# Sixteen experts: split fp32r weight halves replaced by plain fp32 weights in the two column halves of TensorE

### Which function is being tuned?

```
logits = u @ w_router                     # 512 tokens, 16 experts
aff = softmax(logits)
g, idx = top_k(aff.T, 64)                 # each expert takes its 64 best tokens
xin = u[idx]                              # 64 x 1024 for each expert
eo = (silu(xin @ w_gate[e]) * (xin @ w_up[e])) @ w_down[e]     # three 1024 x 1024 matrices
out = zeros.at[idx].add(eo * g)           # rows added back, then x + out
```

### Which lines change?

Expert tiles are no longer split. `chunk` uses the raw fp32 tile: row block c = 0 goes to PSUM partitions 0 to 63 and row block c = 1 to partitions 64 to 127, each with a 64-column stationary operand, so even and odd row blocks add up in the two column halves of the array. The fold, which was there before, now adds even and odd instead of high and low.

```diff
 def expert_tiles(w, e):
-                 ("vv", "vg", "vg", "gg")[s]) for s in range(4)]
+    return [Tile(w[e, s * 256:(s + 1) * 256, :].rearrange("(k p) n -> p k n", p=P), [P, 2, 1024], None)
+            for s in range(4)]
...
+        split = [x for x in freed if x.lo]
...
+        last = split[-NB:]
         for x in self.all:
             while not slots:
                 y = freed.pop(0)
+                slots.append((y.slot, y))
+                if y in last:
+                    slots.append((NS + y.high, y))
+                if y is self.out2[1][1]:
+                    slots += [(NS + NB, y), (NS + NB + 1, y)]
                 if y is self.router[0]:
-                    slots += [(7, None), (8, None)]
+                    slots.append((NS + NB + 2, None))
...
             def gather(e0, s):
+                b = take("ga", e0, s, of=side)
+                for d in (2 * s, 2 * s + 1):
+                    for us in (uh, ul):
                         for i in range(4):
                             r = e.matmul(b[:, (d % 2) * 256:(d % 2 + 1) * 256], us[:, i, d * P:(d + 1) * P], OH[:, i, :],
+                                         start=i == 0 and us is uh, stop=i == 3 and us is ul)
...
             def chunk(name, ex, s, act):
-                for c in range(2):
-                    p.wait_ge("lo", x.n, c)
-                    for v in (x.h, x.l):
-                        for n in range(2):
-                            r = e.matmul(ps[name, ex, n][:, :], act(2 * s + c), v[:, c, n * 512:(n + 1) * 512],
-                                         start=2 * s + c == 0 and v is x.h, stop=2 * s + c == 7 and v is x.l)
+                p.wait_ge("w", x.n)
+
+                for n in range(2):
+                    for c in range(2):
+                        r = e.matmul(ps[name, ex, n][64 * c:64 * c + 64, :], act(2 * s + c), x.raw[:, c, n * 512:(n + 1) * 512],
+                                     start=s == 0, stop=s == 3)
...
             def fold(ex):
+                if ex > 1:
+                    a.wait_ge("chunk", "down", ex - 2, 3)
+                a.wait_ge("mm", "fo", ex, 0)
+                act(HS[ex % 2], view(ps["fo", ex, 0][:, :], 8, 64), ACT.Silu, "ev", "fo", ex, 0)
...
-                tt(hs[:, :, 1, :], view(HT, 8, 64), hs[:, :, 0, :].bitcast(F), ALU.subtract, "hs", ex)
+                tt(hs, view(ps["fo", ex, 1][:, :], 8, 64), hs, ALU.mult, "ev", "fo", ex, 1)
+                v.also("hs", ex)
```

More of the change, by code:

```diff
@@ L165, in place @@
         slots, highs = [(s, None) for s in range(NS)], [(h, None) for h in range(NB)]
-        waits, freed2 = [x for x in self.all if x.lo], [x for x in freed if x.lo]
-        grown = False
+        split = [x for x in freed if x.lo]
+        queue = split[:]
+        for x in (x for x in self.all if x.lo):
+            while not highs:
+                y = queue.pop(0)
+                highs.append((y.high, y))
+            x.high, x.high_before = highs.pop(0)
+        last = split[-NB:]
         for x in self.all:
@@ L236, in program @@
             sem(f"in_x{i}")
-        for i in range(9):
+        for i in range(NS + NB + 3):
             sem(f"slot{i}")
@@ L387, in program @@
         gc = A(16)
-        assert top[0] <= mark_e + 1024 + 8192
-        HS = A(1024, (8, 2, 64), R)
-        XI = place(BASE, 4096, (8, 4, 2, 64), R)
+        HS = [A(512, (8, 64)) for _ in range(2)]
+        XI = place(BASE, 2048, (8, 4, 64))
         GU = A(2048, (2, 1024))
@@ L413, in sync @@
                     s.wait_ge("used", x.before.n)
[L414 to L417, removed]
+                elif x.slot >= NS:
+                    s.wait_ge_all("router")
                 loads[x.slot] += 16
@@ L908, in gather @@
                     p.wait_ge("ul", i)
-                for y, us in ((0, uh), (1, ul)):
-                    b = take("ga", e0, s, y, of=side)
-                    for d in (2 * s, 2 * s + 1):
+                b = take("ga", e0, s, of=side)
+                for d in (2 * s, 2 * s + 1):
+                    for us in (uh, ul):
                         for i in range(4):
                             r = e.matmul(b[:, (d % 2) * 256:(d % 2 + 1) * 256], us[:, i, d * P:(d + 1) * P], OH[:, i, :],
-                                         start=i == 0, stop=i == 3)
-                    r.then_inc(*p.step("mm", "ga", e0, s, y))
+                                         start=i == 0 and us is uh, stop=i == 3 and us is ul)
+                r.then_inc(*p.step("mm", "ga", e0, s))
             def chunk(name, ex, s, act):
@@ L999, in tensor @@
                             fill(left.pop(0))
-                hs = HS if ex < 15 else XI[:, :, 0, :, :]
                 p.wait_ge("hs", ex)
                 for s in range(4):
-                    chunk("down", ex, s, lambda k: hs[:, k, :, :])
+                    chunk("down", ex, s, lambda k: HS[ex % 2][:, k, :])
                     if ex == 14 and s == 1:
@@ L1484, in fold @@
             def fold(ex):
[L1485 to L1494, removed]
+                if ex > 1:
+                    a.wait_ge("chunk", "down", ex - 2, 3)
+                a.wait_ge("mm", "fo", ex, 0)
+                act(HS[ex % 2], view(ps["fo", ex, 0][:, :], 8, 64), ACT.Silu, "ev", "fo", ex, 0)
             for s in range(4):
                 gather(0, s)
[L1498 to L1501, removed]
+            fill(("turn", 0, 0, 0))
             gu_out("gate", 0)
@@ L1521, in scalar @@
                     for s in range(4):
-                        after(w.ex["w_up", 15][s])
                         if left:
@@ L1525, in scalar @@
                     gu_out("up", 15)
[L1526 to L1531, removed]
+                    fold(15)
                 for task in left:
@@ L1537, in scalar @@
                         a.wait_ge("mm", "sc", y, 3, 1)
[L1538 to L1541, removed]
                     c = slice(n * 512, (n + 1) * 512)
-                    a.wait_ge("down", ex, 3, 1)
+                    a.wait_ge("chunk", "down", ex, 3)
                     a.wait_ge("ev", "gc", ex)
@@ L2278, in vector @@
             spread(0)
-            for s in range(4):
-                after(w.ex["w_gate", 0][s])
-                if s < 2:
-                    fill((("turn", "weigh")[s], 0, 0, 0))
+            fill(("weigh", 0, 0, 0))
             gu_out("gate", 0)
@@ L2430, in gpsimd @@
             g.mark("router")
-            after(w.router[0])
-            for s in range(4):
-                after(w.ex["w_gate", 0][s])
-            for ex in range(16):
-                if ex < 15:
-                    after(*w.ex["w_up", ex], *w.ex["w_gate", ex + 1])
-                if ex == 14:
-                    after(*w.ex["w_up", 15])
-                after(*w.ex["w_down", ex])
         block = ctx.enter_context(nc.Block())
```

82 lines of the change are left out of this document (23 added, 59 removed).

### What does the profiler show before the change?

One profiled execution on the slowest core, in us unless ns is written; L12 is line 12 of the kernel. 1 busy time (PEld: TensorE's weight loads), 2 busy tenths in 40 slices (PEclk: granted clock), 3 DMA queues, 4 the chain that ended last, 5 costly groups with the idle time before them and its releaser, 6 DMA issues.

```text
span 2043.3 us, 19503 instructions
## 1 busy us (share of the span) xinstructions
PE 1727.7 (85%) x7726; PEld 1354.8 (66%) x7726; DVE 1230.3 (60%) x1363; ACT 891.7 (44%) x1323; POOL 989.5 (48%) x378
## 2 busy tenths in 40 slices
PE   8995788999999989787988998477887887788786
PEld 6863357788888765646757886356776666677675
DVE  6554552340143246757883124688878988897887
ACT  6546233331232232111363234366556665556563
POOL 2410013344444323314403443488777878787785
PEclk9998799999999989888999999688988988898998
DMA  6201002223323211003101233368777877778773
GB/s 231 78 31 42 0 1 83 78 87 104 103 67 102 85 70 42 21 21 103 62 1 63 83 116 103 136 238 305 260 274 288 294 266 283 266 269 300 286 280 121
DMA packets 111705, 288.25 MB, mean 141 GB/s; under 512 B 4733, under 2 KB 42877, under 8 KB 111294
## 3 DMA queue, kind: packets, MB, share of 16 engines
q1 hardware_dynamic: 111326, 286.94, 39.8%
q10 hardware_dynamic: 288, 0.07, 0.0%
HBM read 284.89 MB, written 2.10 MB: 140 GB/s over the span
## 4 chain that ended last, share of the span: by engine, by line
PE 56%; DVE 29%; ACT 8%; issue 5%; POOL 2%; DMA 0%; DVEq 0%; ACTq 0%; POOLq 0%
DVE m L1553 21%; PE bank L446 11%; PE bank L447 11%; PE bank L448 11%; PE bank L926 6%; ACT m L1031 5%; DVE m L1562 3%; PE bank L746 3%; PE bank L452 2%; ACT m L1028 2%; PE bank L960 2%; PE bank L913 1%; DVE m L1557 1%; DVE m L1571 1%; DVE X L1553 1%
## 5 line engine op out<-in xcount | busy, mean ns | idle before, releaser
L2334 POOL TENSOR_TENSOR m<-m,m 128x1024 fp32r<-128x1024 f32 (+1 forms) x352 | 939.8, 2699 | 835.9 <-ACT m L1031 835.5
L1031 ACT CAST m<-m 128x1024 fp32r<-128x1024 f32 (+2 forms) x616 | 569.8, 981 | 716.4 <-PE bank L448 309.1
L1553 DVE TENSOR_TENSOR m<-m,m 128x1024 fp32r<-128x1024 f32 (+7 forms) x316 | 613.2, 1967 | 135.8 <-ACT m L1031 129.7
L446 PE MATMUL bank<-m,m 128*128 128x512 f32 (+1 forms) x1168 | 461.0, 395 | 20.2 <-DVE m L1562 13.8
L926 PE MATMUL bank<-m,m 128*128 128x512 f32 x1536 | 419.5, 425 | 52.9 <-DVE m L1553 33.1
L447 PE MATMUL bank<-m,m 128*128 128x512 f32 (+1 forms) x1168 | 457.7, 392 | 0.0
L448 PE MATMUL bank<-m,m 128*128 128x512 f32 (+1 forms) x1168 | 457.7, 392 | 0.0
L926 PEld LDWEIGHTS bank<-m,m 128*128 128x128 f32 x1536 | 308.6, 206 | 132.6 <-DVE m L1553 37.8
L446 PEld LDWEIGHTS bank<-m,m 128*128 128x128 f32 x1168 | 220.7, 189 | 73.5 <-DVE m L1562 15.4
L448 PEld LDWEIGHTS bank<-m,m 128*128 128x128 f32 x1168 | 220.4, 189 | 47.5 <-issue 0.9
L447 PEld LDWEIGHTS bank<-m,m 128*128 128x128 f32 x1168 | 220.6, 189 | 46.8 <-issue 1.0
(11 more groups left out here) (120 smaller groups left out, 1263.2 us busy)
## 6 DMA issues: line engine op xcount, KB each, us to landing
m<-in_w_gate SPq DMA_DIRECT2D x64, 1024.0 KB, 7.1
m<-in_w_up SPq DMA_DIRECT2D x64, 1024.0 KB, 5.1
m<-in_w_down SPq DMA_DIRECT2D x64, 1024.0 KB, 5.5
m<-in_w_ff SPq DMA_DIRECT2D x32, 1024.0 KB, 5.2
m<-in_w_in SPq DMA_DIRECT2D x26, 1024.0 KB, 5.1
m<-in_w_out SPq DMA_DIRECT2D x8, 1024.0 KB, 5.1
X<-in_x SPq DMA_DIRECT2D x4, 512.0 KB, 5.1
m<-in_w_branch_attn SPq DMA_DIRECT2D x4, 512.0 KB, 3.4
```

Of the source, the lines that this page charges most:

```text
L446: e.matmul(o, lh, rh, start=first, stop=False)
L1031: e.copy(o, i).then_inc(*a.step(*key))
L1553: e.tensor_tensor(o, x, y, op).then_inc(*v.step(*key))
L2334: e.tensor_tensor(o, x, y, ALU.subtract).then_inc(*g.step(*key))
```

### How long did it take before?

| | |
|---|---|
| median of 3 runs | 2050.5 us (2046.97 to 2066.05) |
| the profiled execution | 2045.07 us, of which the span of the trace is 2043.3 us |
| mean granted TensorE clock | 0.922 |
| busy: PE, DVE, ACT, POOL | 1727.7, 1230.3, 891.7, 989.5 us |
| first expert matmul (L926) to the end | 1314.2 to 2043.3 us: 729 us |
| moved by DMA | 288.25 MB, of which 192 loads of 1 MB (201.3 MB) are expert weights |

### What happened to the run time?

Faster: a run takes 9.7% less time than it did.

The changed kernel takes 1855.1 us (median of 4 runs, 1848.78 to 1880.04) where the kernel before takes 2048.74 (2043.23 to 2066.05): a ratio of 0.903, with a 95% interval of 0.896 to 0.911. The forecast was 1878 us, between 1845 and 1938. The profiled execution took 1848.78 us, with a span of 1846.8.

The account below looks back on a forecast made before the run. Making low halves and its queues bound the kernel; afterwards TensorE: 1310 + 330 + 160 + 36 + 18 + 9 = 1863 us, plus 8 gives span 1871, 1873 with surroundings, 1878 as median; range 1845 to 1938 us.

Parts of the forecast that it names:

- The bound: Expert stage after the change: TensorE's sum ends at 1863 us, the loads' sum at 365 GB/s at 1843 us.
- near tie: TensorE's and the loads' sums lie 20 us apart, neither covering all the other's waits: 8 us added to the larger.
- The tile: TensorE's expert matmuls: 1.72 us a tile if both column halves run at once, 3.44 if not; 192 tiles take 330 us.
- The reading of L567: Existing 64-column fp32 matmuls alternating halves: same record rate at half the clock as L597 on the whole array, so two at once.
- the weight loads a rival: Each expert record would wait for its own load of 64 columns: 1955 us, or 2032 one after another; chance 0.04.
- The other work: TensorE's scatters, folds and other tasks in the expert stage, unchanged by the change: 160 us, bounds 160 and 195.
- the end: Last evacuation of down and last scatters after the expert tiles, without scatter time counted elsewhere: 9 us.
- The trips: TensorE going between column halves and whole array in the expert stage: 128 times 0.28, 36 us; bounds zero and twice that.
- The waits: TensorE's remaining waits in the expert stage, for evacuations before scatters and the turn, and restarts: 18 us, bounds 5 and 45.
- The clock: TensorE's granted clock in the expert stage: 1.0 expected with waits of 2 us, against 0.89 before.
- The rival at 0.90: Granted clock stays at 0.90 in the expert stage, TensorE's 544 us become 604: 1938 us; chance 0.07.
- The start: First expert matmul at 1310 us instead of 1314.2, the router's chain some 4 us earlier; bounds 0 and 7.

Follow-up runs that it names:

- The first experiment: The changed kernel with both row blocks of a tile sent to the same column half: 2128.92 us, ratio 1.033 to the kernel before.
- the nine-slot kernel: The changed kernel without the three load slots made of the high buffers, so nine in the expert stage: 1854.01 us, ratio 0.905 to the kernel before.
- the grouped one: The changed kernel with two small tasks behind every second tile instead of one behind each: 1847.44 us, in a second job 1847.77 us.
- half columns: The changed kernel with every expert matmul on 256 columns of weights instead of 512, all loads kept: 1813.08 us.

### Why was the prediction right, step by step?

*The bound.* TensorE's sum was the larger, and TensorE bounds the kernel: right. That 8 us had to be added for a near tie was wrong, since the loads' sum was too high; their rate is 409 GB/s and not 365. The three windows of 10 us had loads at a DMA share near one and moved 382 GB/s at most; why they stayed under 409 is open. One sign that the prediction named did not come: over 340 GB/s in all slices of the stage. Two of them moved 326, and the time still followed TensorE.

*The tile.* 1.72 us: measured 1.72. The reading of L567 at half the clock carried over from 129 columns to 512. Its other half, that L597 on the whole array ran at the full clock, stands in no row of the prediction but in this window of the kernel before, in which most of the row of L597 lies:
```profile
142.00:146.00 4.00, 4.00 (x27) 3.21 (x25) 1.92 (x6) 2.16 (x7) 0.00 (x0) 1.00 0.00 0
```
L925's weight loads don't show (the stage's weight loads are busy 44 to 49 us of 100, beside matmuls). The first experiment shows the other side of it: without overlap a tile takes 3.44 and the change is a loss. The Trainium skill's rule on weight loads (page TensorE: Matmul & The Clock Gate, Part 3: Packing small matmuls), which made the weight loads a rival, doesn't decide here.

*The other work.* Forecast 160. By subtraction it comes to 544.6 - 330 - 37 - 9 - 9 = 159, the two nines being the waits and the end as counted below. In bounding it the prediction put a tenth of the time at the low clock; a granted 0.90 between levels of 0.5 and 1.0 is a fifth. Nothing in the forecast hangs on that.

*The trips.* 128 x 0.28 = 36 us was forecast; it is 110 x 0.34 = 37. Two errors cancel: the earlier trace rows gave 0.19 for going in and the way back was a guess at 0.09. Measured in the trace are 0.15 in (0.10 at the first record, 0.05 at the second pair) and 0.19 out. The number of trips was taken too high, since not each of the eight steps of an expert has tile, other work and tile in turn.

*The waits.* 18 us forecast, 12.1 measured: 7.6 in front of the scatters and 4.5 in front of the turn. Of the 7.6, 2.8 stand in front of the last scatters (1836.88 above), which the forecast counts in its end, so 9 us compare with the 18: right in place, half in size. The end is 9 us, as forecast.

*The clock.* Near 1.0 forecast, 1.00 in the windows. The rival at 0.90 is out, and so are the others, by the rows above.

*The start.* 1310 forecast, 1302.3 measured. ScalarE's table load in the changed kernel:
```profile
1265.96 3.93 ACT L1028 CAST m<-m 128x1024 fp32r<-128x1024 f32 x4
1269.91 1.28 ACT L1025 ACT_TABLE_LOAD   x1
```
It comes 10 us earlier than in the earlier trace rows. Of the start's 12 us, 5.0 had been won already before the router stage (a variation from run to run: the nine-slot kernel, changed alike but for its slots, comes to the same place 5.9 us later than it), and 7 in the router's chain, where I had said 4.

*The sum.* The span came out 24 us under the forecast's 1871: the start 8, the near tie 8, the waits 9, the other work 1, less 1 for the trips; the rest is rounding. The profiled execution was then 6 us under its median; I had said 5. So the number was hit in part by luck: the near tie and the waits were 8 and 9 us too high, which the range covers, and the trips' two errors cancel. The mechanism, full overlap with TensorE as the bound, was right.

*What the whole change was worth.* 184.4 us in the stage: 137.3 for the subtractions (the kernel before without them), 47.1 for the casts and the move to fp32 in halves. These shares hold for this order of taking things away, since in front of L960 one wait lay behind another. The latter is 40.3 of idle time, and 16 for the clock's last step (0.97 on the mean of that kernel's windows, so 3% of 535 us of work), less the 10 that TensorE's own work grows by, with tiles 27 us shorter and 37 us of trips: 46 together. One of the causes in the prediction's first part is incomplete: the waits in front of L960 were VectorE's lateness with subtractions, but 38.9 of their 43.7 us stay when these are gone, held then by ScalarE's queue. In the changed kernel, which has neither subtractions nor casts in the stage, 7.6 us are left. The prediction had counted the casts as freed time on ScalarE and nothing more.

### What carries over to other kernels?

Where two fp32 matmuls of 64 rows of output can go to different column halves, they cost here what one costs, and the order of the four in a tile doesn't matter; what costs is each change between halves and whole array, 0.34 us here, so work of one kind is best done in longer runs. Splitting weights to feed a faster form of matmul must be priced with the engines that make the halves, and with every evacuation queued behind a cast that waits for a buffer or a load (argued from waits here). And a bound by loads should be read from a kernel in which little else is left: a DMA share of 0.96 here meant neither a bound nor the loads' full rate.

### What did the runs show of the hardware that was not expected?

The loads of one core sustained 409 GB/s over some 410 us. TensorE overlapped matmuls of different column halves that were not neighbours in its queue (A A B B in 1.94 us a tile). VectorE's subtraction of 128x1024 elements takes 1.23 us where it runs alone, as in this row of the kernel before's timeline, and 2.52 on the mean in the stage, where GpSimd's own subtractions run at 3.01:
```profile
1715.78 1.23 DVE L1553 TENSOR_TENSOR m<-m,m 128x1024 fp32r<-128x1024 f32 x1 [0.26 <-ACT m L1031]
```
Of the subtractions in that stage that stand singly in VectorE's timeline, six ran with GpSimd idle and took 1.21 us each; twenty ran with GpSimd busy for nine tenths of their time or more and took 2.86 on the mean (1.21 to 3.39).

The stretch between 120 and 190 us, with many small matmuls, has a granted clock that differs between executions of nearly the same program. Windows of the changed kernel and of the grouped one (its first profile):
```profile
120.00:190.00 70.00, 60.29 (x306) 40.72 (x307) 39.61 (x82) 36.81 (x118) 0.00 (x0) 0.96 0.10 31
```
```profile
120.00:190.00 70.00, 67.68 (x259) 49.09 (x258) 28.28 (x76) 20.97 (x65) 0.00 (x0) 0.63 0.00 1
```
At 0.63 TensorE is busy for longer with fewer matmuls. With half columns it was 0.52, and in other executions 0.78 and 0.87. The kernels don't differ in this stretch. The first expert matmul comes at 1302.3 us with 0.96 and at 1332.7 with 0.52, 30 us later, so this stretch can explain most of the spread between runs of one kernel; what decides the clock there stays open.
